# Weight chunks of one expert with two rows on a partition, in the first mixture of experts

### What is the reference?

```python
def expert_block(args):                       # one block of gathered tokens and its expert
    xblk, e = args
    hid = jax.nn.silu(xblk @ w_gate[e]) * (xblk @ w_up[e])     # w_gate, w_up: [16, 1024, 1024]
    return hid @ w_down[e]                                     # w_down: [16, 1024, 1024]
...
out = zeros.at[row_tok].add(yb * row_w[:, None])
```

### What was edited?

A chunk now holds 256 weight rows of one expert, two successive rows (8192 bytes) on each partition. The eight steps become four blocks `c` of two steps `a`; within a block both steps of a bank are done before the next bank. Each block takes four chunks, one for each expert, and releases them at four points. The transposes pick their columns at a stride of two to match, and the two that stood after two steps now stand together after the block.

```diff
--- before.py
+++ after.py
@@ -1632,7 +1632,7 @@
 
 
 def quad_order(E):
-    return [(m, 4 * q + 2 * i, k) for m, q in quad_groups(E) for k in range(KT) for i in range(2)]
+    return [(m, 4 * q + i, c) for m, q in quad_groups(E) for c in range(4) for i in range(4)]
 
 
 def quad_experts(K, NT, E, F, C, rows, H2, ACC):
@@ -1719,7 +1719,8 @@
             def turn(kind, q, k, source):
                 bank = bank_for((kind, q, k))
                 for b in range(B):
-                    ins = pe.transpose(bank[:, b * P:b * P + P], source[:, b, k * P:k * P + P], K.IDENT[:, :])
+                    columns_of = source[:, b, :].rearrange("p (c j a) -> p c a j", c=4, a=2)
+                    ins = pe.transpose(bank[:, b * P:b * P + P], columns_of[:, k // 2, k % 2, :], K.IDENT[:, :])
                 ins.then_inc(util.sem, util.up())
 
             def turn_rows(q, k):
@@ -1733,27 +1734,31 @@
 
             def group(m, q, left, ready, between):
                 g = at[(m, q)]
-                for k in range(KT):
-                    read((ready, q, k))
+                for c in range(4):
                     w = []
                     for b in range(B):
-                        while 2 * len(w) <= piece[b][3]:
+                        while len(w) <= piece[b][3]:
                             w.append(K.take(pe))
                         for half in range(2):
                             bank = 2 * b + half
-                            if k == 0 and g:
+                            if c == 0 and g:
                                 wait_empty(pe, g, bank)
-                            for j in range(4):
-                                i = piece[b][j]
-                                ins = pe.matmul(K.PS[32 * j:32 * j + 32, bank, :],
-                                                left[:, k, b * P + 32 * j:b * P + 32 * j + 32],
-                                                w[i // 2][:, i % 2, half * 512:half * 512 + 512],
-                                                start=k == 0, stop=k == KT - 1, skip_group_check=True)
-                                if (b, half, j) in ((1, 1, 1), (2, 1, 3)):
-                                    ins.then_inc(released.sem, released.up())
-                            if k == KT - 1 and bank < 2 * B - 1:
+                            for a in range(2):
+                                k = 2 * c + a
+                                if bank == 0:
+                                    read((ready, q, k))
+                                for j in range(4):
+                                    i = piece[b][j]
+                                    ins = pe.matmul(K.PS[32 * j:32 * j + 32, bank, :],
+                                                    left[:, k, b * P + 32 * j:b * P + 32 * j + 32],
+                                                    w[i][:, a, half * 512:half * 512 + 512],
+                                                    start=k == 0, stop=k == KT - 1, skip_group_check=True)
+                                    if a and half and (b, j) in ((0, 2), (1, 1), (2, 0), (2, 3)):
+                                        ins.then_inc(released.sem, released.up())
+                            if c == 3 and bank < 2 * B - 1:
                                 ins.then_inc(filled.sem, filled.up())
-                    between(k)
+                    between(2 * c)
+                    between(2 * c + 1)
 
             def nothing(k):
                 pass
@@ -2621,9 +2626,9 @@
                 return w[c * 256:c * 256 + 256, :].rearrange("(p k) n -> p k n", k=2)
             return w.rearrange("(p k) n -> p k n", p=P)
 
-        def four_chunk(gate, up, down, matrix, e, k):
-            w = {"gate": gate, "up": up, "down": down}[matrix]
-            return w[e:e + 2, k * P:k * P + P, :].rearrange("e p n -> p e n")
+        def four_chunk(gate, up, down, matrix, e, c):
+            w = {"gate": gate, "up": up, "down": down}[matrix][e]
+            return w[c * 256:c * 256 + 256, :].rearrange("(p a) n -> p a n", a=2)
 
         G = lambda name, layer: A[name][layer]
         K.chunks = [columns(A["ada_w"][0], c) for c in range(24)]
```

### What does the profiler show before the change?

How to read it: one execution, slowest core, us unless ns; L and a number is a source line. 1 busy time by engine, 2 the same in 40 slices (tenths; PEclk the granted TensorE clock), 3 DMA queues, 4 the chain that set the end, 5 groups by cost and what they waited for, 6 DMA issues and landing times. The chain is left out here.

```text
span 2702.9 us, 32194 instructions
## 1 busy us (share of the span) xinstructions
PE 2042.5 (76%) x13067; PEld 1116.0 (41%) x13067; DVE 701.6 (26%) x1890; ACT 427.0 (16%) x806; POOL 81.8 (3%) x87
## 2 busy tenths in 40 slices
PE   2596796676869999999767968777777373558885
PEld 1285455455743333332255653222222262445543
DVE  0106303586311101011224631000000316441112
ACT  0203201362101000000022510000000112211111
POOL 0000000000000000000100000000000000001111
PEclk9698898998969999999987989999999686669998
DMA  7911021983249999999910028999999520129996
GB/s 235 294 63 32 27 72 57 329 286 134 81 168 383 372 405 373 410 376 410 381 64 32 1 79 357 421 421 420 421 420 419 194 90 1 62 83 412 399 402 260
DMA packets 233615, 665.45 MB, mean 246 GB/s; under 512 B 19918, under 2 KB 137459, under 8 KB 196598
## 3 DMA queue, kind: packets, MB, share of 16 engines
q1 hardware_dynamic: 216036, 625.40, 60.8%
q0 software_dynamic: 10944, 23.09, 2.3%
q10 hardware_dynamic: 6482, 14.80, 1.5%
HBM read 653.78 MB, written 26.23 MB: 252 GB/s over the span
## 5 line engine op out<-in xcount | busy, mean ns | idle before, releaser
L2007 PE MATMUL PS<-ring,AREA 128*64 128x512 f32 x1792 | 418.2, 609 | 124.3 <-DMA ring<-moe_w_down_in 38.7
L1748 PE MATMUL PS<-ring,AREA 128*32 128x512 f32 x4608 | 508.5, 597 | 0.4 <-DMA ring<-moe_w_up_in 0.3
L132 PE MATMUL PS<-ring,AREA 128*128 128x256 f32 (+2 forms) x1496 | 331.4, 384 | 10.0 <-PEq L88 10.0
L132 PEld LDWEIGHTS PS<-ring,AREA 128*128 128x128 f32 x1496 | 285.9, 192 | 54.5 <-issue 17.1
L2007 PEld LDWEIGHTS PS<-ring,AREA 128*64 128x64 f32 x1792 | 143.1, 139 | 362.7 <-issue 347.5
L1748 PEld LDWEIGHTS PS<-ring,AREA 128*32 128x32 f32 x4608 | 144.7, 110 | 326.7 <-issue 319.5
L485 PE MATMUL PS<-IDENT,AREA 128*128 128x128 f32 (+1 forms) x286 | 58.6, 394 | 176.7 <-PEq L88 176.7
L2020 PE MATMUL PS<-ring,AREA 128*64 128x256 f32 x1024 | 121.6, 392 | 20.4 <-DMA ring<-w_gate_in 13.5
L132 PE MATMUL PS<-AREA 128*64 128x128 f32 (+5 forms) x616 | 125.1, 364 | 5.9 <-ACT AREA L722 3.1
L132 PE MATMUL PS<-AREA,ring 128*128 128x512 f32 (+1 forms) x336 | 118.6, 517 | 14.3 <-PEq L88 14.3
L485 PEld LDWEIGHTS PS<-IDENT,AREA 128*128 128x128 f32 (+1 forms) x286 | 53.6, 210 | 182.0 <-issue 181.5
(11 more groups left out here) (325 smaller groups left out, 1692.7 us busy)
## 6 DMA issues: line engine op xcount, KB each, us to landing
ring<-moe_w_gate_in SPq DMA_DIRECT2D x128, 1024.0 KB, 8.6
ring<-moe_w_up_in SPq DMA_DIRECT2D x128, 1024.0 KB, 10.0
ring<-moe_w_down_in SPq DMA_DIRECT2D x128, 1024.0 KB, 8.7
ring<-ada_w_in SPq DMA_DIRECT2D x48, 1024.0 KB, 11.8
ring<-w_gate_in SPq DMA_DIRECT2D x32, 1024.0 KB, 9.9
ring<-w_up_in SPq DMA_DIRECT2D x32, 1024.0 KB, 10.4
ring<-w_down_in SPq DMA_DIRECT2D x32, 1024.0 KB, 10.2
ring<-w_ada_in SPq DMA_DIRECT2D x24, 1024.0 KB, 6.8
```

The source lines that it names most:

```text
L132: ins = pe.matmul(out, left, right, start=first and i == 0, stop=last and i == len(pairs) - 1, skip_group_check=True)
L1748: ins = pe.matmul(K.PS[32 * j:32 * j + 32, bank, :], left[:, k, b * P + 32 * j:b * P + 32 * j + 32], w[i // 2][:, i % 2, half * 512:half * ...
L2007: ins = pe.matmul(K.PS[i * C:i * C + C, first_bank + half, :], left[:, (2 * c + k) * P + i * C:(2 * c + k) * P + i * C + C], pair[i][:, k, ...
```

### What were the times without the change?

| what | value |
| --- | --- |
| median of 3 runs | 2709.87 us (2704.43 to 2712.33) |
| the profiled execution | 2704.68 us, its span 2702.9 us |
| tensor engine, matmuls | 2042.5 us busy, 76% of the span |
| products of the first mixture (L1748) | 4608 of 597 ns mean, four overlapping, 787.0 to 1327.6 us |
| packets of the weight queue | 216036, 625.40 MB |
| median landing of a 1 MB chunk, 832 to 1328 us | gate 7.9, up 10.2, down 8.4 us |

### Did it help?

About level: a run takes 0.24% more time than it did.

The kernel got slower, by little but clear of noise: 2719.23 us (median of 20 runs, 2711.19 to 2726.74) against 2711.07 us (20 runs of before, 2704.43 to 2717.97). The ratio that goes with these runs is 1.0024, with a 95% interval of 1.0014 to 1.0034.

The account below looks back on a forecast made before the run. The prediction took the tensor engine to set the pace in the first mixture, with the DMA engines just as full. Terms of -4, -4 and +5 us summed to -3 us, giving 2707 us, range 2698 to 2719.

Parts of the forecast that it names:

- no clear change: Whole kernel: a time within 0.3% of before, given chance 0.64; faster by over 0.3% had 0.17, slower 0.19.
- the right danger: Ring of weight chunks, first mixture: slack falls from 112 products or more to 96 or so, about 10.4 us.
- the first term: First mixture: packets of 8192 instead of 4096 bytes remove most of the 6.1 us of weight waits, -4 us.
- an unlikely case: Ring waits of 0.4 us at each of 48 blocks, ending at 2726 us; slower by over 0.3% had chance 0.19.
- merging: First mixture: transposes in sixes instead of threes, 21 batches vanish, each saving 0.2 us of switching, -4 us.
- the stride: First mixture: transposed columns taken at a stride of two, about 0.03 us more for each of 168 transposes, +5 us.

### Why the prediction of no clear change was wrong

The forecast was 2707 us, within 2698 to 2719; measured were 2719.23 us against 2711.07 us, ratio 1.0024 (interval 1.0014 to 1.0034). It had the right bottleneck (the tensor engine's pace) and named the right danger, a shorter time for the ring of chunks, but left it out of its sum.

**The main cause is the shorter notice in the ring of weight chunks.** The old loop released a chunk's slot 112 or 114 records of products before its next data was wanted (a product leaves two records). The new one takes two chunks at the start of each block and gives the last two back only at its end, 96 to 99 records ahead, 10.3 us at full clock. Just after each down group three stores of 512 KB go out on another queue, and a weight chunk issued beside them takes 12 to 14 us to land, before (12.0 to 13.4 us, in a second profile up to 14.5 us) as after (11.9 to 13.9 us). The old notice, about 13 us with transposes, nearly covered that; the new one does not. With the change the products waited 9.4 us for chunks (9.2 us in a second profile), before 0.9 us (2.2 us). Three of the waits stand beside the stores and make 7.7 us; another, of 1.1 us, was for a chunk that landed after 10.8 us, in a group without transposes. Giving the slots back later in the old kernel, and nothing else, made it 1.0030 times as long (1.0018 to 1.0042) and its mixture 546.5 us, against 547.4 us with the change and 540.6 and 542.1 us without. Issuing the stores one block apart, in the changed kernel, brought the mixture back to 540.8 us and the kernel to 1.0008 (0.9993 to 1.0023).

**The step that failed is the first term: larger packets would remove most of the 6.1 us of waits for weights, -4 us.** It took those waits for a shortage of bandwidth, and set 420 GB/s of a later stage against the 406 to 411 GB/s asked for here. Larger packets took nothing off them: with the new loops and 4096-byte packets the kernel took 1.0036 of before (1.0023 to 1.0049), with 8192-byte packets 1.0035 beside it (1.0019 to 1.0051), and the products waited 10.0 us and 9.4 us. The median landing of the up weights did fall from 10.1 to 9.1 us, but it is 9.1 us with 4096-byte packets too, and 9.0 us in the old kernel with the late releases. The 6.1 us also stood at the engine's weight loads, which run ahead; at the products themselves the view of before had 0.3 us:

```profile
PE PS L1748 <- DMA ring<-moe_w_up_in: 0.3, 1, 0.3
```

So there was next to nothing to win, and this term measured +8.5 us (from 0.9 to 9.4 us) in place of -4 us. The old waits were all for single chunks of the three up groups beside whose starts the stores go out. Six of the nine stand in the last up group, at 1252 to 1278 us, where no transposes lengthen the notice and chunks still took 11.6 to 12.0 us, some of them issued after the stores had landed; whether a faster transfer would have shortened those is open, as no run had one.

**The ring was named as the danger, but weighed against the wrong landing time.** The prediction counted 112 and 96 records rightly, but compared 10.4 us with the median landing of 10.2 us, and priced it at 0.4 us for each of 48 blocks, 2726 us, as an unlikely case. The median hides the tail: the landings of 12 to 14 us, beside the stores, stood in the trace of before, at the starts of three up groups. Comparing these with the notice gives 1 to 3 us at each. In the changed kernel, chunks issued just after the stores land after 13.3 us in the median, and after 9.0 us where the stores are spread. By the Trainium skill, "DMA: Bandwidth & Descriptors", section "Queues, rings and completion order", each DMA engine takes turns between the queues that have work for it; the traces agree with that.

**Transposes in batches of six in place of three, with columns at a stride of two: each effect has the forecast sign, net -3 us where +1 us was forecast.** A batch of three cost 0.61 us beyond the products; a strided batch of six costs 1.05 us. Before, 42 threes and 3 sixes (0.94 us each) make 28.4 us; after, 24 sixes make 25.2 us. Split by the kernel with contiguous sixes (0.94 us each), merging gains 5.8 us (forecast 4) and the stride costs 2.6 us (forecast 5: it took 0.18 us for six, and 0.11 us was measured). The 24 transposes in a row before the last group add 0.3 us.

**The clock was not in the sum.** Around the end of the wait of 3.05 us at 1251 us the granted clock was at the lower level for 6.8 us, which cost 2.9 us. Two stretches of 3.4 us that follow the token products cost 3.2 us in the profile of before; only one of them stood in the profile after, 1.7 us. The sum of the mixture: +8.5 for waits, -3.2 and +0.3 for transposes, +1.4 for the clock make +7.0 us, measured +6.8 us.

### What carries over to other kernels?

When a loop that consumes a ring of buffers is reshaped, count for every slot how much work lies between its release and the next data's first use, and compare that time with the longest landings in the trace, beside whatever else is transferred there, not with the median or the mean bandwidth. Bigger chunks of reuse (a block in place of a step) hold more slots at once, and in a ring of fixed size this comes off the notice. Where a burst of stores makes the long landings, spreading it can help: here it took the mixture from 547.4 to 540.8 us.

### What did the runs show of the hardware?

- The kind of wait that a view names can be wrong: four waits put down to "issue", of up to 3.2 us, ended 0.1 us after the landing of a weight chunk.
- Loading 128 x 128 floats into the array takes longer from columns at a stride of two. The transposes' loads (ns, minimum/median/maximum), before and after:

```profile
L1722 PEld LDWEIGHTS PS<-IDENT,AREA x192: 137/140/231, 781.4 to 1286.5; 128*128 128x128 f32 x192
```

```profile
L1723 PEld LDWEIGHTS PS<-IDENT,AREA x192: 194/209/226, 781.3 to 1293.2; 128*128 128x128 f32 x192
```

  The Trainium skill, "SBUF — State Buffer", section "Door 1: The DMA port swizzle", says that fp32 can be read at a stride of up to four elements for free. For these loads that does not hold: 140 ns grow to 209 ns at a stride of two. The changed kernel with contiguous columns, still in sixes, is back at 140 ns, so it is the stride and not the batch:

```profile
L1722 PEld LDWEIGHTS PS<-IDENT,AREA x192: 137/140/231, 780.5 to 1290.4; 128*128 128x128 f32 x192
```

  On the path it is 0.11 us for six.
- The same 3 us of standing still did not always lower the clock: after 3.18 us at 1116 us the next products ran at full rate, while around the end of 3.05 us at 1251 us the granted clock was halved for 6.8 us. In a second profile of the same kernel it was halved for 3.4 us after each of the two long waits (3.1 and 2.5 us).
